# Four edits to a hybrid decoder block on eight cores: order of the first SSM loads, place of the first tile's norm, split first weight load, chunk-wise first down product

## The chip, the cores and the metric

The kernel runs on the 8 cores of one Trainium2 chip. Every core runs the same program on its own 2 of the 16 sequences (4096 tokens of width 1024); the cores exchange nothing. The metric is the device time of the slowest core in microseconds (us). Each core has five engines with a queue each, which run in order and wait for each other through semaphores: PE (TensorE, matmuls and transposes), ACT (ScalarE), DVE (VectorE), POOL (GpSimd) and SP (SyncE, which here only issues DMAs; its queue stands as SPq in the rows).

## What is computed

```python
h = rmsnorm(x, norm_mix_g)
proj = h @ w_in                       # q, k, v (12 heads of 64), u (512), two gates (2 x 1024)
q, k = partial_rope(q, pos), partial_rope(k, pos)
# three groups of 4 heads: (window, dilation) = (128,1), (512,4), (2048,16)
# banded causal attention per group, groups merged by a softmax over their log-sum-exp
attn_d = attn @ w_attn_out
ssm_out = s5_branch(u, ...)           # 32 groups x 16 channels, diagonal complex SSM, 64 states,
                                      # gelu, then za * sigmoid(zb) with [za, zb] = y @ w_glu
x = x + (gate0 * attn_d + gate1 * ssm_out) @ w_out
h2 = rmsnorm(x, norm_ffn_g)
x = x + (silu(h2 @ w_ffn_gate) * (h2 @ w_ffn_up)) @ w_ffn_down     # inner width 2816
return rmsnorm(x, norm_final_g)
```

## The kernel before

The program is written out by hand for each engine; nothing schedules it. The order on an engine is the order in which the functions are called, and every wait is a `wait_ge` on a named semaphore. `q` is the sequence (0 or 1). Each sequence goes through stage B (attention, with the SSM scan woven in) and stage D (gates, merge, output product); then stage F, the FFN, takes both sequences in eight blocks of 512 tokens.

**Start of stage B.** Tiles of 128 tokens are loaded to `xst` (`sp_a`), their sum of squares and the root are made on ACT (`act_a`), DVE multiplies (`dve_a`, L520, writes `htm`), PE transposes `htm` (`pe_a`, L530), DVE copies the result to `h_fm` (`dve_a_evac`, L536). The attention has 48 blocks (index `ix`): `proj(ix)` makes q and k (L810, eight matmuls with the columns 0 to 511 of the weights) and then v (L816, columns 512 to 767) from `h_fm` and the weights `wg`; ACT copies them out (`evac`: L942, L944 for q and k, L950 for v), POOL applies the rotation (L1163 to L1167), PE transposes (`transp`, L828), DVE copies to `qkT` (`qkcopy`, L1033). `proj(1)` needs the second tile in `h_fm`, and its v part needs `qkT` of block 0, because these share a bank of PSUM. The weights are 128 x 6144 values, read as float32 and written as bfloat16 by one DMA that POOL issues (L1681), as soon as the first x tile is there.

On DVE and ACT the start also makes the powers of the SSM's transition (`dve_setup_powers`, L296 to L323; `act_setup_powers`, L270 to L278) and then, on DVE, the input matrices BX and BYs (`dve_setup_b`, L333 to L339). DVE does the powers, tile 0, tile 1, `dve_setup_b`, and then goes on with block 0.

**SSM matrices.** In blocks 2 to 27 of the first sequence, eight sets of SSM matrices are made (o = 0 to 7) and written by SP to a buffer in DRAM: `sp_mats_out` (L457 to L464, one part `mats` and one part `kpad`), then `sp_mats_toeplitz` (L475: 16 DMAs that read `kpad` in a shifted pattern and write the Toeplitz rows of the buffer). Set 7 is written out at SP's index 26 and its Toeplitz rows at index 27. The first reads back were all placed behind that: at index 27 `sp_c_first` waits for all Toeplitz rows, all `mats`, all `kpad` and the tables, and loads `matg` (the matrices of the first product, L767) and `tab` (tables, L774) of set 0; index 28 loads those of set 1; `maty` (the matrices of the second product, L779) of sets 0 and 1 follow at 29 and 30. At each index SP first stores a block's result (`att<-ob`, L1254) and loads one that a later block takes up (`st<-att`, L1262); DVE needs that `st` in block `ix`, four after SP's index. On PE, `pe_c` runs the first SSM product of set 0 (GS, L647) in block 30, that of set 1 in block 31, and the second product of set 0 (YO, L665 to L670) in block 32. GS of set 1 waits until DVE has multiplied both halves of set 0 by the tables (L730, L732).

**FFN.** In each block `pe_ffn` runs 22 pairs of gate and up products (L1645, L1650), 128 of the 2816 inner columns each; ACT and DVE turn them into `actb`. Then come eight down products (L1666), k = 0 to 7, of 22 matmuls each (tile `k // 2` of 128 tokens, output half `k % 2`), each adding up in one of three banks (k % 3); from k = 3 on a product waits until DVE has taken the bank (`o_sum`). Between them `pe_f_tr` transposes the next block's tiles (L1536). The down weights `wd` are 22 pieces of 128 rows, loaded by POOL (L1479) behind the gate and up weights: pieces 0 to 11 at once, 12 to 21 after the last output product of stage D. All count on one semaphore, `wdf_in`, and in the first block PE waits for all 22 before the first transposes and down product.

## Time and profile before

| | us |
|---|---|
| median of the 3 runs (2169.13, 2169.56, 2397.72) | 2169.56 |
| the profiled execution: device time | 2161.52 |
| the profiled execution: span of the slowest core (5), first to last instruction | 2160.0 |
| spans of all eight cores | 2146.1 to 2160.0 |
| PE busy in the span of core 5 | 1973.8 (91%) |
| DVE, ACT, POOL busy | 956.1, 904.1, 354.5 |

All durations come from the one profiled execution, on its slowest core. A row of a timeline gives the start in us from the start of the span, the duration, engine, source line, operation and tiles, and in brackets how long the engine had been idle and what ended that.

### The profile page before, as it was taken

How to read it: one execution, taken by the hardware profiler on the slowest of the kernel's cores; microseconds unless marked ns; L12 is line 12 of the kernel's file. 1: busy time of each engine (PE TensorE's matmuls, PEld its weight loads, DVE VectorE, ACT ScalarE, POOL GpSimd, SP SyncE). 2: the span in 40 equal slices, each digit the busy share in tenths (PEclk: the TensorE clock that was granted, in tenths of full speed). 3: DMA queues.
4: the chain of work that ended last, by engine and by line, in shares of the span. 5: the costliest groups of instructions: out<-in, count | busy, mean ns of one | idle time of the engine just before them, and what ended most of it. 6: DMA issues, size and time to landing. Idle time of an engine off the chain costs nothing.

```text
span 2160.0 us, 37358 instructions; the slowest of 8 cores (2146.1 to 2160.0 us)
## 1 busy us (share of the span) xinstructions
PE 1973.8 (91%) x11880; PEld 1040.1 (48%) x11880; DVE 956.1 (44%) x1986; ACT 904.1 (42%) x1752; POOL 354.5 (16%) x644
## 2 busy tenths in 40 slices
PE   4888658799999999869999998999999999999998
PEld 2555446544444667644444444444444444444443
DVE  5984647645554547854454322232323222222322
ACT  4666537725444655773243232232424242323311
POOL 1555635400001235640000200000000000000000
PEclk9999879899999999989999999999999999999999
DMA  6526457662333333675234792111111202020201
GB/s 182 144 72 146 119 144 209 159 125 89 117 127 100 98 88 110 163 159 117 79 117 111 147 196 78 46 69 49 59 59 39 78 20 98 20 98 16 82 1 59
DMA packets 81132, 215.50 MB, mean 100 GB/s; under 512 B 15408, under 2 KB 37168, under 8 KB 76720
## 3 DMA queue, kind: packets, MB, share of 16 engines
q1 hardware_dynamic: 73600, 166.45, 23.6%
q0 software_dynamic: 7344, 46.66, 12.9%
q8 instruction: 103, 1.69, 0.3%
q14 instruction: 85, 0.70, 0.1%
HBM read 205.48 MB, written 57.39 MB: 122 GB/s over the span
## 4 chain that ended last, share of the span: by engine, by line
PE 76%; DVE 6%; issue 5%; DMA 4%; ACT 4%; SPq 2%; POOL 1%; DVEq 0%; another core or an unknown queue 0%; ACTq 0%; POOLq 0%
PE bank L1666 14%; PE bank L1645 14%; PE bank L1650 14%; PE bank L1349 5%; PE bank L1354 5%; PE bank L1398 4%; PE bank L810 4%; PE bank L1375 2%; PE bank L1370 2%; PE bank L613 2%; PE bank L816 2%; PE bank L1365 1%; PE bank L859 1%; SPq L475 1%; DMA tab<-ssm_tab 1%
## 5 line engine op out<-in xcount | busy, mean ns | idle before, releaser
L1645 PE MATMUL bank<-h2fm,wgu 128*128 128x512 bf16 x1408 | 332.6, 379 | 1.2 <-DVE xres L1454 1.2
L1650 PE MATMUL bank<-h2fm,wgu 128*128 128x512 bf16 x1408 | 332.6, 379 | 0.0
L1623 DVE TENSOR_TENSOR actb<-silu,bank 128x512 bf16<-128x512 f32 x176 | 121.1, 688 | 426.0 <-PE bank L1650 412.3
L1666 PE MATMUL bank<-wd,actb 128*128 128x512 bf16 x1408 | 309.6, 380 | 0.0
L1585 ACT ACTIVATE silu<-bank 128x512 f32<-128x512 f32 x176 | 105.2, 598 | 407.1 <-PE bank L1645 405.7
L1645 PEld LDWEIGHTS bank<-h2fm,wgu 128*128 128x128 bf16 x1408 | 137.7, 98 | 167.5 <-issue 1.6
L1650 PEld LDWEIGHTS bank<-h2fm,wgu 128*128 128x128 bf16 x1408 | 137.8, 98 | 166.1
L1666 PEld LDWEIGHTS bank<-wd,actb 128*128 128x128 bf16 x1408 | 136.9, 98 | 160.2 <-issue 1.3
L810 PE MATMUL bank<-wg,h_fm 128*128 128x512 bf16 x768 | 193.1, 397 | 4.4 <-DMA wg<-wqkv 3.1
L960 ACT ACTIVATE prob<-bank,ob 128x256 bf16<-128x256 f32 (+1 forms) x384 | 136.9, 430 | 118.8 <-DVE ob L1053 93.7
L1510 ACT ACTIVATE junkf<-xr 128x1024 bf16<-128x1024 f32 x32 | 33.8, 1058 | 226.6 <-DVE xr L1603 226.6
L1349 PE MATMUL bank<-h_fm,dpw 128*128 128x512 bf16 x512 | 124.4, 387 | 0.9 <-ACT sA L1413 0.9
L810 PEld LDWEIGHTS bank<-wg,h_fm 128*128 128x128 bf16 x768 | 87.8, 122 | 70.7 <-issue 17.6
L1354 PE MATMUL bank<-h_fm,dpw 128*128 128x512 bf16 x512 | 121.3, 380 | 0.0
L816 PE MATMUL bank<-wg,h_fm 128*128 128x256 bf16 x768 | 102.7, 278 | 19.4 <-DVE qkT L1033 19.4
L816 PEld LDWEIGHTS bank<-wg,h_fm 128*128 128x128 bf16 x768 | 83.0, 120 | 47.5 <-issue 30.8
L1603 DVE TENSOR_TENSOR xr<-bank,xr 128x512 f32<-128x512 f32 x64 | 44.2, 690 | 137.6 <-PE bank L1666 137.5
L1398 PE MATMUL bank<-wos,mrg 128*128 128x512 bf16 x384 | 89.2, 395 | 10.2 <-DVE xres L1454 10.2
L1053 DVE CUSTOM_DVE_ANT_0 bank<-bank,smask,st 128x128 f32<-128x128 f32 (+1 forms) x256 | 87.4, 403 | 21.5 <-PE bank L848 13.3
L1163 POOL TENSOR_TENSOR rp<-q,ropec 128x128 f32<-128x128 f32 x96 | 61.3, 638 | 208.4 <-ACT qktm L944 207.1
L1436 DVE TENSOR_TENSOR sE<-sE,bank 128x512 f32<-128x512 f32 x64 | 44.0, 688 | 93.8 <-ACT sE L1417 93.8
L1413 ACT ACTIVATE sA<-bank 128x512 f32<-128x512 f32 x64 | 38.3, 598 | 101.2 <-PE bank L1349 101.0
(194 smaller groups left out, 2845.5 us busy)
## 6 DMA issues: line engine op xcount, KB each, us to landing
xst<-x SPq DMA_DIRECT2D x32, 512.0 KB, 6.7
xres<-x SPq DMA_DIRECT2D x32, 512.0 KB, 5.1
x1buf<-xres SPq DMA_DIRECT2D x32, 512.0 KB, 3.6
xf<-x1buf SPq DMA_DIRECT2D x32, 512.0 KB, 4.3
xr<-x1buf SPq DMA_DIRECT2D x32, 512.0 KB, 3.3
out<-xr SPq DMA_DIRECT2D x32, 512.0 KB, 2.6
maty<-ssm_mats SPq DMA_DIRECT2D x16, 896.0 KB, 6.3
dpw<-wdp POOLq DMA_DIRECT2D x8, 1664.0 KB, 14.9
```

Source lines behind the costliest of these rows:

```text
L810: ins = e.matmul(bQK[:, :], lhsT=hblk[:, kc, :], rhs=W3[:, kc, 0:512], start=kc == 0, stop=kc == 7)
L816: ins = e.matmul(bV, lhsT=hblk[:, kc, :], rhs=W3[:, kc, 512:768], start=kc == 0, stop=kc == 7)
L960: ins = e.activation(out=prob[ix % 2][:, h * 256:(h + 1) * 256][:, cols], in_=bS2[par][:, (h // 2) * 256:(h // 2 + 1) * 256][:, cols], fun ...
L1053: ins = e.tensor_tensor_reduce(out=seen, in0=seen, in1=smask[:, lo:256], scale=-0.125, scalar=first, op0=ALU.add, op1=ALU.min, accum_out=o ...
L1349: ins = e.matmul(bG0[:, :], lhsT=W[:, kc, cs], rhs=H3[:, kc, tsl], start=kc == 0, stop=kc == 7)
L1354: ins = e.matmul(bG1[:, :], lhsT=W[:, 8 + kc, cs], rhs=H3[:, kc, tsl], start=kc == 0, stop=kc == 7)
L1398: ins = e.matmul(bO[half][:, :], lhsT=MG3[:, kc, i * 128:(i + 1) * 128], rhs=WO3[:, kc, half * 512:(half + 1) * 512], start=kc == 0, stop= ...
L1585: e.activation(out=silu[m % 2][:], in_=banks[m % 2][:, :], func=AF.Silu).then_inc(sg["f_silu"], 1)
L1623: e.tensor_tensor(out=AC3[:, c, :], in0=silu[m % 2][:], in1=banks[2 + m % 2][:, :], op=ALU.mult).then_inc(sg["f_act"], 1)
L1645: ins = e.matmul(banks[m % 2][:, :], lhsT=W[:, kc, cs], rhs=H2[:, kc, :], start=kc == 0, stop=kc == 7)
L1650: ins = e.matmul(banks[2 + m % 2][:, :], lhsT=W[:, 8 + kc, cs], rhs=H2[:, kc, :], start=kc == 0, stop=kc == 7)
L1666: ins = e.matmul(bF[k % 3][:, :], lhsT=AC3[:, c, i * 128:(i + 1) * 128], rhs=WDF[c][:, half * 512:(half + 1) * 512], start=c == 0, stop=c ...
```

## The change

Four places are edited.

1. **First SSM loads.** `sp_c_first` is gone. `matg` of sets 0 and 1 is loaded at SP's indices 25 and 26, `tab` at 27 and 28, `maty` at 29 and 30. The waits are split: the first `matg` waits for the `mats` of sets 0 to 6 and for the last use of what it overwrites; the first `tab` waits for the `mats` and `kpad` of set 7 and the tables; only the first `maty` waits for the Toeplitz rows. For the second sequence the order stays as it was.
2. **Tile 0.** ACT makes the root of tile 0 between the exponentials and the sines of the powers; DVE norms and copies tile 0 before it multiplies the sines. Behind the powers DVE norms tile 1, then makes BX and BYs, then copies tile 1 out.
3. **First weights.** The first load of `wg` becomes two DMAs: columns 0 to 511 of each of the eight row groups (q and k), then columns 512 to 767 (v), on a semaphore of its own that the first v product waits for.
4. **First down product.** In the first FFN block the products k = 0, 1, 2 are made together: for each of the 22 weight pieces three matmuls, one into each bank. PE waits for pieces 0 to 11, before piece 12 for 12 to 16, before piece 17 for 17 to 21, on three semaphores. The transposes of the next block's first tile now stand ahead of the wait for the weights.

```diff
--- before.py
+++ after.py
@@ -271,6 +271,7 @@
             e.wait_ge(sg["s_mag"], 1)
             e.activation(out=r16[:], in_=lrdt[:], func=AF.Exp, scale=16.0)
             e.activation(out=MAG[:], in_=MAG[:], func=AF.Exp)
+            act_a(e, 0)
             e.wait_ge(sg["s_ang"], 1)
             e.activation(out=PI[:], in_=ANG[:], func=AF.Sin, scale=6.2831845)
             e.activation(out=KT[:], in_=ANG[:], func=AF.Abs).then_inc(sg["s_func"], 1)
@@ -305,6 +306,9 @@
             step(e.tensor_tensor(out=w2[:], in0=li, in1=li, op=ALU.mult))
             step(e.tensor_tensor(out=w1[:], in0=w1[:], in1=w2[:], op=ALU.add))
             step(e.reciprocal(out=w3[:], in_=w1[:]))
+            e.wait_ge(sg["ident_in"], 32)
+            dve_a(e, 0)
+            dve_a_evac(e, 0)
             e.wait_ge(sg["s_func"], 3)
             step(e.tensor_tensor(out=PR[:], in0=PR[:], in1=MAG[:], op=ALU.mult))
             step(e.tensor_tensor(out=PI[:], in0=PI[:], in1=MAG[:], op=ALU.mult))
@@ -755,10 +759,7 @@
         def sp_c_gs(e, q, o):
             n = q * 8 + o
             if q == 0 and o == 0:
-                e.wait_ge(sg["s_toep_out"], 8 * 256)
-                e.wait_ge(sg["s_mats_out"], 8 * 64)
-                e.wait_ge(sg["s_kpad_out"], 8 * 64)
-                e.wait_ge(sg["s_tab_out"], 64)
+                e.wait_ge(sg["s_mats_out"], 7 * 64)
                 e.wait_ge(sg["s_e"], 8)
                 e.wait_ge(sg["s_q"], 8)
                 e.wait_ge(sg["s_mtr"], 8)
@@ -768,12 +769,18 @@
 
         def sp_c_tab(e, q, o):
             n = q * 8 + o
+            if q == 0 and o == 0:
+                e.wait_ge(sg["s_mats_out"], 8 * 64)
+                e.wait_ge(sg["s_kpad_out"], 8 * 64)
+                e.wait_ge(sg["s_tab_out"], 64)
             if o >= 2:
                 e.wait_ge(sg["c_p"], 2 * (n - 1))
             for k in range(2):
                 e.dma_start(out=tab[o % 2][k][:], in_=ssm_tab[k, :, o * 512:(o + 1) * 512]).then_inc(sg[f"tabs{o % 2}_in"], 16)
 
         def sp_c_y(e, q, o):
+            if q == 0 and o == 0:
+                e.wait_ge(sg["s_toep_out"], 8 * 256)
             if o >= 2:
                 e.wait_ge(sg["c_y"], 2 * (q * 8 + o - 1))
             e.dma_start(out=maty[o % 2][:], in_=ssm_mats[o][:, MAT_M3:MAT_W]).then_inc(sg[f"maty{o % 2}_in"], 16)
@@ -787,12 +794,8 @@
                 if MY_AT[q][o] == ix:
                     sp_c_y(e, q, o)
 
-        def sp_c_first(e, q):
-            e.wait_ge(sg["a_normed"], 16 * (q + 1))
-            sp_c_gs(e, q, 0)
-            sp_c_tab(e, q, 0)
-
-        C_FIRST = [{28: (sp_c_gs, 1), 29: (sp_c_y, 0), 30: (sp_c_y, 1)}, {7: (sp_c_gs, 1), 8: (sp_c_y, 0), 10: (sp_c_y, 1)}]
+        C_FIRST = [{25: ((sp_c_gs, 0),), 26: ((sp_c_gs, 1),), 27: ((sp_c_tab, 0),), 28: ((sp_c_tab, 1),), 29: ((sp_c_y, 0),), 30: ((sp_c_y, 1),)},
+                   {6: ((sp_c_gs, 0), (sp_c_tab, 0)), 7: ((sp_c_gs, 1), (sp_c_tab, 1)), 8: ((sp_c_y, 0),), 10: ((sp_c_y, 1),)}]
 
 
         def pe_b(e, q):
@@ -812,6 +815,8 @@
                 if ix >= 1:
                     e.wait_ge(sg["b_evac"], n)
                     e.wait_ge(sg["b_qkT"], N0 + max(ix - 1, 1))
+                if q == 0 and ix == 0:
+                    e.wait_ge(sg["wg0v_in"], 16)
                 for kc in range(8):
                     ins = e.matmul(bV, lhsT=hblk[:, kc, :], rhs=W3[:, kc, 512:768], start=kc == 0, stop=kc == 7)
                 ins.then_inc(sg["b_proj"], 1)
@@ -982,7 +987,6 @@
 
             if q == 0:
                 act_setup_powers(e)
-                act_a(e, 0)
                 act_a(e, 1)
             for k_ in range(3):
                 evac(k_)
@@ -1095,11 +1099,9 @@
 
             if q == 0:
                 dve_setup_powers(e)
-                e.wait_ge(sg["ident_in"], 32)
-                for t in range(2):
-                    dve_a(e, t)
-                    dve_a_evac(e, t)
+                dve_a(e, 1)
                 dve_setup_b(e)
+                dve_a_evac(e, 1)
             qkcopy(0)
             if q == 0:
                 for t in range(2, 4):
@@ -1264,13 +1266,11 @@
                     if ix + 11 < 16:
                         sp_a(e, ix + 11)
                     sp_setup_out(e, ix)
-                if ix == (27, 6)[q]:
-                    sp_c_first(e, q)
                 if ix in C_FIRST[q]:
-                    load, o = C_FIRST[q][ix]
-                    load(e, q, o)
-                    if load == sp_c_gs:
-                        sp_c_tab(e, q, o)
+                    if C_FIRST[q][ix][0] == (sp_c_gs, 0):
+                        e.wait_ge(sg["a_normed"], 16 * (q + 1))
+                    for load, o in C_FIRST[q][ix]:
+                        load(e, q, o)
                 sp_c(e, q, ix)
 
         def sp_setup_out(e, ix):
@@ -1476,7 +1476,7 @@
             e.dma_start(out=WGUt[i][:], in_=wgu[i]).then_inc(sg[f"wgu{i % 5}_in"], 16)
 
         def load_wd(e, c):
-            e.dma_start(out=WDF[c][:], in_=wfd[c * 128:(c + 1) * 128, :]).then_inc(sg["wdf_in"], 16)
+            e.dma_start(out=WDF[c][:], in_=wfd[c * 128:(c + 1) * 128, :]).then_inc(sg["wdf_in" if c < 12 else "wdf_mid_in" if c < 17 else "wdf_end_in"], 16)
 
         def pool_f(e):
             load_wgu(e, 0)
@@ -1650,13 +1650,30 @@
                         ins = e.matmul(banks[2 + m % 2][:, :], lhsT=W[:, 8 + kc, cs], rhs=H2[:, kc, :], start=kc == 0, stop=kc == 7)
                     ins.then_inc(sg["f_up"], 1)
                 if blk == 0:
-                    e.wait_ge(sg["wdf_in"], 16 * NFC)
+                    pe_f_tr(e, 4)
+                    for c in range(NFC):
+                        if c in (0, 20, 21):
+                            e.wait_ge(sg["f_act"], max(c, 19) + 1)
+                        if c == 0:
+                            e.wait_ge(sg["wdf_in"], 16 * 12)
+                        if c == 12:
+                            e.wait_ge(sg["wdf_mid_in"], 16 * 5)
+                        if c == 17:
+                            e.wait_ge(sg["wdf_end_in"], 16 * 5)
+                        for k in range(3):
+                            i, half = k // 2, k % 2
+                            ins = e.matmul(bF[k][:, :], lhsT=AC3[:, c, i * 128:(i + 1) * 128], rhs=WDF[c][:, half * 512:(half + 1) * 512],
+                                           start=c == 0, stop=c == NFC - 1)
+                            if c == NFC - 1:
+                                ins.then_inc(sg["f_down"], 1)
                 for i in range(4):
                     n = 4 * blk + i
-                    if more:
+                    if more and n >= 1:
                         pe_f_tr(e, 4 * (blk + 1) + i)
                     for half in range(2):
                         k = 2 * n + half
+                        if k < 3:
+                            continue
                         if k >= 3:
                             e.wait_ge(sg["o_sum"], k - 2)
                         for c in range(NFC):
@@ -1678,7 +1695,9 @@
 
         def pool_all(e):
             e.wait_ge(sg["a_x0_in"], 16)
-            e.dma_start(out=wqs[0][:], in_=wqkv[0]).then_inc(sg["wg0_in"], 16)
+            w0 = wqkv[0].rearrange("p (k c) -> p k c", k=8)
+            e.dma_start(out=W3s[0][:, :, 0:512], in_=w0[:, :, 0:512]).then_inc(sg["wg0_in"], 16)
+            e.dma_start(out=W3s[0][:, :, 512:768], in_=w0[:, :, 512:768]).then_inc(sg["wg0v_in"], 16)
             pool_b(e, 0)
             pool_d(e, 0)
             e.dma_start(out=wqs[0][:], in_=wqkv[0]).then_inc(sg["wg0_in"], 16)
```

On DVE, at the start of the program, this stands before between the end of the powers and block 0 (`htm` with a number is a buffer of the normed tile, `fms` the last result of the powers, `t`, BX, BYs belong to `dve_setup_b`):

```order
L323 TENSOR_SCALAR fms<-w_107,cst 128x32 [waits s_step]
L520 SCALAR_TENSOR_TENSOR htm_50<-xst_46,rs,gain 128x1024 [waits s_step,ident_in,a_root]
L536 COPY h_fm<-bank 128x8x128 [waits a_tr]
L520 SCALAR_TENSOR_TENSOR htm_51<-xst_47,rs,gain 128x1024 [waits a_root]
L536 COPY h_fm<-bank 128x8x128 [waits a_tr]
L333 TENSOR_TENSOR t_101<-s_bs,fre 128x512 [waits s_b_in]
L334 TENSOR_TENSOR t_102<-s_bs,fms 128x512 [waits s_step]
L335 TENSOR_TENSOR BX<-t_101,t_102 128x512 [waits s_step]
L336 TENSOR_TENSOR t_101<-s_bs,fre 128x512 [waits s_step]
L337 TENSOR_TENSOR t_102<-s_bs,fms 128x512 [waits s_step]
L338 MEMSET BX 128x16 [waits s_step]
L339 TENSOR_TENSOR BYs<-t_101,t_102 128x512 [waits s_step]
L1033 COPY qkT_64<-bank 128x512 [waits s_powers,b_tr]
```

and this now (first the place in the middle of the powers where tile 0 stands, then what follows the powers):

```order
L308 RECIPROCAL w_109<-w_107 128x32 [waits s_step]
L524 SCALAR_TENSOR_TENSOR htm_50<-xst_46,rs,gain 128x1024 [waits s_step,ident_in,a_root]
L540 COPY h_fm<-bank 128x8x128 [waits a_tr]
L313 TENSOR_TENSOR PR<-PR,MAG 128x544 [waits s_func]
```

```order
L327 TENSOR_SCALAR fms<-w_107,cst 128x32 [waits s_step]
L524 SCALAR_TENSOR_TENSOR htm_51<-xst_47,rs,gain 128x1024 [waits s_step,a_root]
L337 TENSOR_TENSOR t_101<-s_bs,fre 128x512 [waits s_b_in]
L338 TENSOR_TENSOR t_102<-s_bs,fms 128x512 [waits s_step]
L339 TENSOR_TENSOR BX<-t_101,t_102 128x512 [waits s_step]
L340 TENSOR_TENSOR t_101<-s_bs,fre 128x512 [waits s_step]
L341 TENSOR_TENSOR t_102<-s_bs,fms 128x512 [waits s_step]
L342 MEMSET BX 128x16 [waits s_step]
L343 TENSOR_TENSOR BYs<-t_101,t_102 128x512 [waits s_step]
L540 COPY h_fm<-bank 128x8x128 [waits s_powers,a_tr]
L1037 COPY qkT_64<-bank 128x512 [waits b_tr]
```

Tile 0's two instructions have moved up by 14, ahead of the products with the sines, and tile 1's copy has moved behind BX and BYs.

On SP, from the Toeplitz rows of set 6 (index 25) to the first `maty`, this stands before:

```order
L1254 DMA att<-ob_74 128x264 [waits b_fold]
L1262 DMA st_88<-att 128x264 [waits ob0_out,ob1_out,ob2_out,ob3_out,b_mult]
L475 DMA ssm_mats<-kpad 16x4x128 [waits s_kpad_out,s_pad_out]
L475 DMA ssm_mats<-kpad 16x4x128 x7
L475 DMA ssm_mats<-kpad 16x4x256 x8
L767 DMA matg_152<-ssm_mats 128x1536 [waits a_normed,s_toep_out,s_mats_out,s_kpad_out,s_tab_out,s_e,s_q,s_mtr]
L774 DMA tab_145<-ssm_tab 128x512
L774 DMA tab_146<-ssm_tab 128x512
L1254 DMA att<-ob_71 128x264 [waits b_fold]
L1262 DMA st_85<-att 128x264 [waits ob0_out,ob1_out,ob2_out,ob3_out,b_mult]
L767 DMA matg_153<-ssm_mats 128x1536
L774 DMA tab_147<-ssm_tab 128x512
L774 DMA tab_148<-ssm_tab 128x512
L1254 DMA att<-ob_72 128x264 [waits b_fold]
L1262 DMA st_86<-att 128x264 [waits ob0_out,ob1_out,ob2_out,ob3_out,b_mult]
L779 DMA maty_154<-ssm_mats 128x3584
```

and now, from the same Toeplitz rows on:

```order
L479 DMA ssm_mats<-kpad 16x4x256 x8
L768 DMA matg_152<-ssm_mats 128x1536 [waits a_normed,s_mats_out,s_e,s_q,s_mtr]
L1256 DMA att<-ob_73 128x264 [waits b_fold]
L1264 DMA st_87<-att 128x264 [waits ob0_out,ob1_out,ob2_out,ob3_out,b_mult]
L461 DMA ssm_mats<-MOa_132 128x1536 [waits s_m01,s_m3]
L462 DMA ssm_mats<-MOb_134 128x1024
L464 DMA ssm_mats<-MOb_134 64x1024
L465 DMA ssm_mats<-MOb_134 64x1024
L468 DMA kpad<-KB 16x256 [waits s_kdve]
L468 DMA kpad<-KB 16x256 x3
L768 DMA matg_153<-ssm_mats 128x1536
```

```order
L479 DMA ssm_mats<-kpad 16x4x256 x8
L779 DMA tab_145<-ssm_tab 128x512 [waits s_mats_out,s_kpad_out,s_tab_out]
L779 DMA tab_146<-ssm_tab 128x512
L1256 DMA att<-ob_71 128x264 [waits b_fold]
L1264 DMA st_85<-att 128x264 [waits ob0_out,ob1_out,ob2_out,ob3_out,b_mult]
L779 DMA tab_147<-ssm_tab 128x512
L779 DMA tab_148<-ssm_tab 128x512
L1256 DMA att<-ob_72 128x264 [waits b_fold]
L1264 DMA st_86<-att 128x264 [waits ob0_out,ob1_out,ob2_out,ob3_out,b_mult]
L786 DMA maty_154<-ssm_mats 128x3584 [waits s_toep_out]
```

The loads of `matg` have moved ahead of the last 16 Toeplitz DMAs, and the wait for these (`s_toep_out`) now stands at `maty`.

On PE, at the end of the first FFN block's gate and up products, before:

```order
L1650 MATMUL bank<-h2fm,wgu_182 128x512 x7
L1536 MATMUL bank<-identb,h2tm_211 128x128 [waits wdf_in,f_normed,f_evac]
L1536 MATMUL bank<-identb,h2tm_211 128x128 x7
L1666 MATMUL bank<-wd_183,actb 128x512 [waits f_act]
L1666 MATMUL bank<-wd_184,actb 128x512
L1666 MATMUL bank<-wd_185,actb 128x512
L1666 MATMUL bank<-wd_186,actb 128x512
L1666 MATMUL bank<-wd_187,actb 128x512
```

and now:

```order
L1650 MATMUL bank<-h2fm,wgu_182 128x512 x7
L1536 MATMUL bank<-identb,h2tm_211 128x128 [waits f_normed,f_evac]
L1536 MATMUL bank<-identb,h2tm_211 128x128 x7
L1665 MATMUL bank<-wd_183,actb 128x512 [waits f_act,wdf_in]
L1665 MATMUL bank<-wd_183,actb 128x512 x2
L1665 MATMUL bank<-wd_184,actb 128x512 x3
```

```order
L1665 MATMUL bank<-wd_199,actb 128x512 x3
L1665 MATMUL bank<-wd_200,actb 128x512 [waits wdf_end_in]
L1665 MATMUL bank<-wd_200,actb 128x512 x2
L1665 MATMUL bank<-wd_201,actb 128x512 x3
L1665 MATMUL bank<-wd_202,actb 128x512 x3
L1665 MATMUL bank<-wd_203,actb 128x512 [waits f_act]
L1665 MATMUL bank<-wd_203,actb 128x512 x2
L1665 MATMUL bank<-wd_204,actb 128x512 [waits f_act]
L1665 MATMUL bank<-wd_204,actb 128x512 x2
L1536 MATMUL bank<-identb,h2tm_212 128x128 [waits f_normed,f_evac]
L1536 MATMUL bank<-identb,h2tm_212 128x128 x7
L1683 MATMUL bank<-wd_183,actb 128x512 [waits o_sum]
```

The transposes (L1536) wait for no weights any more, and the first 66 matmuls go piece by piece, three at a time.

## Rows read from the trace of the kernel before

**Rows 1.** Page, part 5: costliest groups; count, then busy us, mean ns of one, idle

```profile
L1666 PE MATMUL bank<-wd,actb 128*128 128x512 bf16 x1408 | 309.6, 380 | 0.0
```

**Rows 2.** Timeline of PE, the start

```profile
24.15 3.57 PE L810 MATMUL bank<-wg,h_fm 128*128 128x512 bf16 x8 [3.13 <-DMA wg<-wqkv]
...
31.01 1.89 PE L810 MATMUL bank<-wg,h_fm 128*128 128x512 bf16 x8
36.31 1.86 PE L816 MATMUL bank<-wg,h_fm 128*128 128x256 bf16 x8 [3.42 <-DVE qkT L1033]
```

**Rows 3.** Timeline of DVE, the start

```profile
11.23 0.35 DVE L307 RECIPROCAL w<-w 128x32 f32<-128x32 f32 x1
12.71 0.73 DVE L309 TENSOR_TENSOR PR<-PR,MAG 128x544 f32<-128x544 f32 x1 [1.12 <-ACT PR L278]
...
18.07 0.24 DVE L323 TENSOR_SCALAR fms<-w,cst 128x32 f32<-128x32 f32 x1
...
21.74 1.28 DVE L520 SCALAR_TENSOR_TENSOR htm<-xst,rs,gain 128x1024 bf16<-128x1024 f32 x1
29.96 0.69 DVE L536 COPY h_fm<-bank 128x1024 bf16<-128x1024 bf16 x1 [6.95 <-PE bank L530]
...
34.76 0.82 DVE L339 TENSOR_TENSOR BYs<-t,t 128x512 f32<-128x512 f32 x1
```

**Rows 4.** Timeline of ACT, the start

```profile
6.43 0.64 ACT L273 ACTIVATE MAG<-MAG 128x544 f32<-128x544 f32 x1
...
12.51 1.04 ACT L506 ACTIVATE junk<-xst 128x1024 bf16<-128x1024 f32 x1
...
13.72 1.28 ACT L511 ACT_TABLE_LOAD   x1
```

**Rows 5.** DMA view: issues of 0 to 45 us (count, size, median us to landing)

```profile
wg<-wqkv POOLq DMA_DIRECT2D x1, 1536.0 KB, 16.6
```

**Rows 6.** Tile view of wg, whole span: times to landing

```profile
DMA to landing us min/median/max: 11.9/15.2/36.2
```

**Rows 7.** Timeline of PE around the first SSM products

```profile
307.18 1.86 PE L647 MATMUL bank<-U,matg 128*128 128x128 bf16 x16 [16.13 <-DMA matg<-ssm_mats]
...
314.49 1.06 PE L647 MATMUL bank<-U,matg 128*128 128x128 bf16 x16
...
319.73 0.27 PE L665 MATMUL bank<-maty,U 128*128 128x256 bf16 x1
```

**Rows 8.** Timeline of SP's queue around the last Toeplitz rows

```profile
289.91 9.93 SPq L475 DMA_DIRECT2D ssm_mats<-kpad  x16
302.13 0.33 SPq L767 DMA_DIRECT2D matg<-ssm_mats  x1
302.51 0.90 SPq L774 DMA_DIRECT2D tab<-ssm_tab  x2
...
311.17 0.43 SPq L779 DMA_DIRECT2D maty<-ssm_mats  x1
```

**Rows 9.** Timeline of DVE: the first product with the tables

```profile
312.73 0.68 DVE L730 TENSOR_TENSOR m<-bank,tab 128x512 f32<-128x512 f32 x1
```

**Rows 10.** Tile view of tab: its DMAs' times to landing

```profile
DMA to landing us min/median/max: 3.2/5.8/18.3
```

**Rows 11.** Tile view of maty: its DMAs' times to landing

```profile
DMA to landing us min/median/max: 4.8/6.3/17.3
```

**Rows 12.** Timeline of PE at the first down products

```profile
1303.14 1.01 PE L1536 MATMUL bank<-identb,h2tm 128*128 128x128 bf16 x8 [5.92 <-DMA wd<-wfd]
1303.95 10.60 PE L1666 MATMUL bank<-wd,actb 128*128 128x512 bf16 x44
...
1314.83 9.66 PE L1666 MATMUL bank<-wd,actb 128*128 128x512 bf16 x44
```

**Rows 13.** Tile view of wd: issues (first and last start) and times to landing

```profile
L1479 POOL DMA_DIRECT2D wd<-wfd x22: 537/633/723, 1225.4 to 1236.3; - x22
...
DMA to landing us min/median/max: 39.8/53.2/66.5
```

## The prediction

> **What bounds the kernel now.** I read the page first, then the waits of PE, the engine that is busy for 91% of the span. Its costliest groups are matmuls of 128x512 outputs that follow each other without a pause; for the down products the page shows 380 ns for one, busy time 309.6 us for 1408 of them and no idle time before them [rows 1]. So 220 ns of PE per matmul is the pace there (309.6 / 1408), and the FFN gives nothing beyond its one pause. Work of PE is not changed by the edits; what they can give back is time in which PE stands still. The waits of PE have three such places, and each was then read in the timelines of the engines around it: the start, up to the second v product at 36.31 [rows 2]; a pause of 16.13 us ahead of the first SSM product at 307.18 [rows 7]; and one of 5.92 us ahead of the first down product [rows 12].
>
> **The start (edits 2 and 3).** Before, PE begins the first q/k product at 24.15, when the weights land [rows 2]; they were issued at about 7.4 and took 16.6 us [rows 5]. The second q/k product starts at 31.01 and the second v product at 36.31, which waits for `qkT` of block 0 [rows 2]. DVE could not write `qkT` earlier, because tile 1's copy at 29.96 came first, and then BX and BYs up to 34.76 + 0.82 = 35.58 [rows 3]. This v product is what the start is worth: everything behind it on PE follows in order.
>
> Now the new order, by the old durations. ACT has finished MAG at 6.43 + 0.64 = 7.07; the square of tile 0 takes 1.04 and a table load 1.28 [rows 4], and with the two small steps the root is there at about 10.2. DVE comes to it at 11.23 + 0.35 = 11.58 [rows 3], so this costs DVE no wait. Norm 1.28, transposes on the idle PE about 1.3, copy 0.69: tile 0 is in `h_fm` at 14.9. The sines start later by a tile (3.1 us with the load) and end near 13.5: hidden behind tile 0's copy. ACT pays one more table load, 1.28, under the same cover; without it, it would be on the path. The rest of the powers takes 12.71 to 18.31 before [rows 3], 5.6 us, so it ends at 20.5; tile 1's norm (1.28) at 21.8; BX and BYs, 30.6 to 35.6 before, 5.0 us, at 26.9; tile 1's copy 27.6. The second q/k product could start at 27.7, `qkT` is there at 28.1, and the second v product would start at 29.5: 6.8 us before 36.31.
>
> That is the upper end, and the weights decide whether it is reached. The first v product now waits for the second piece, and behind it on PE stand tile 1's transposes. Adding v (1.9), transposes (0.6), copy (0.7), q/k (1.7) and 0.2 of hand-over, the second v product starts 5.1 us after the second piece lands, if that is after 24.4. All the weights together took 16.6 us while x tiles shared the queues. At the same pace two thirds are there after some 11.7 us, at 19.1, and the rest at 24.0; the 6.8 us hold. The pieces have eight times as many rows to copy, each a third or two thirds of 1/8 of the old row, and no row of this trace has a POOL load cut in this way. Also tile 4 is requested some 7 us earlier now and takes its share. The bounds are the shortest and the longest load of `wg` in the trace, 11.9 and 36.2 us [rows 6]; the nearest is the same load in the same place, 16.6. I take 2 us later than that for the second piece, 26, which puts the second v product at 31.1: a gain of 5.2 us, from 3.2 (second piece at 28) to 6.8.
>
> The Trainium skill, in "DMA: Bandwidth & Descriptors", section "Queues, rings and completion order", says that a DMA engine takes turns between the queues that have work and changes over only after a packet. By that rule smaller rows on POOL's queue would give it a smaller share beside the x tiles on SP's, and this is the first rival below.
>
> Further on, I take this lead as kept: the x tiles, the stores and the later weights are all issued after waits for work that moves with it. No row shows a stop at a fixed time.
>
> **First SSM loads (edit 1).** Before, SP issues the last 16 Toeplitz DMAs from 289.91 for 9.93 us, waits until they have landed, and issues `matg` at 302.13; PE gets it at 307.18 [rows 7, 8]. Now `matg` of set 0 goes out before that, near 283, so PE starts the first SSM product as soon as it comes to it, 307.18 - 16.13 = 291.05. But this is not the gain: the SSM product of set 1 waits until DVE has multiplied by `tab`, and `tab` still stands behind the Toeplitz DMAs in SP's queue. Two `matg` issues now stand ahead of these, 0.4 each, so they end at 299.84 + 0.8 = 300.6; the wait for the landing, 2.3 us up to 302.13, is not in front of `tab` any more. Its two DMAs take 0.90 to issue [rows 8], so 301.5, and 3.2 to 5.8 us to land [rows 10]; I take 4, as fewer loads go out with it. At 305.5 DVE starts the first product with `tab`, which stood at 312.73 with 0.68 [rows 9]: 7.2 us earlier. Both products take 1.4, and the SSM product of set 1 starts near 307.0 against 314.49 [rows 7]: 7.4 us. Queued behind `tab` on SP are the store and load of a block, 1.1, then `tab` of set 1, and again 1.1; `maty` goes out near 304.9 instead of 311.17 and lands 6.3 later [rows 11], at 311.2. PE wants it at 319.73 - 7.4 = 312.3 [rows 7], so it is just hidden; with 1.1 us more it would be the next to be late. The `st` for block 30 is 0.4 later by the `matg` ahead of it, and DVE waits for that one; I take it off: 7.0 us, from 4 (`tab` at 5.8 and `maty` 2 us late) to 8.2 (`tab` at 3.2).
>
> **First down product (edit 4).** Before, PE stops at 1303.14 - 5.92 = 1297.2, and the third product (k = 2) starts at 1314.83 as the first of 44 matmuls in 9.66 us [rows 12], so it is done at 1319.6: 22.4 us. The 44 before it took 10.60 [rows 12], 0.9 more, since the first ones behind the pause were slower, and the transposes 1.01. Now: transposes 0.45, 66 matmuls at 0.216 (9.5 / 44), 14.3, and the second transposes 0.45, 15.2 in all. That is 7.2 us less. The weights land between 1225.4 + 39.8 = 1265.2 and 1236.3 + 66.5 = 1302.8 [rows 13], 1.8 us apart; piece 11 at 1285 and piece 16 at 1294 are there when PE comes at 1297.7, and PE reaches piece 17 after 51 matmuls, at 1308.7, 6 us after the last. The loads are issued after waits for stage D, so they move with it. New is that all three banks are full at about the same time: the fourth product waits for DVE's addition into the first (0.7 and the hand-over), with two matmuls and the transposes, 0.9 us, beside it. I take 0.2 off: 7.0 us, from 6.0 to 7.2 while a matmul costs the same when the bank changes each time. The trace has no such run of 128x512 matmuls. Below nothing: if each one had to end before the next, 0.380 [rows 1] instead of 0.216, the 66 would cost 10.8 more.
>
> **Sum.** 5.2 + 7.0 + 7.0 = 19.2 us. The profiled execution took 2161.5 (span 2160.0), so it would be 2142.3. The median of the runs, 2169.56, is 8 us above that execution; I apply the difference to it: 2150.4.
>
> **The rivals.**
> - The second piece of the weights lands late, at 28 to 31. For it: the finer rows and tile 4's earlier request. Against: the bytes and the queues are the same. At 29.6 the start gives 1.6 us instead of 5.2, and the time is 2154.0. By the skill's rule above it would be this case.
> - The SSM wait moves to the tables or to `maty`, because everything that was held back lands together. For it: `maty` has only 1.1 us to spare and has taken up to 17.3 [rows 11]. Against: the loads are spread over SP's indices. Edit 1 then gives 3 us: 2154.4.
> - The start's lead is lost before block 30, in a wait that does not move with it. No row speaks for one; the time would be 2155.6.
> - Changing banks makes the down product dearer, 0.380 for each: 2150.4 + 10.8 = 2161.2.
> - Slower than before: the second piece lands as late as the worst `wg` load, 36.2 us after its issue near 8.1, at 44.3 [rows 6]. The second v product starts at 49.4 instead of 36.31, the start loses 13.1, the other two give 14.0, which is 2168.7; it decides for slower from 45.2 on. Against it: that load ran beside other work, and here 16.6 was measured with the queues full. The worst case of the edit is thus about no change, a little beyond it is slower.
>
> **How the numbers follow.** Forecast (all three within their bounds, 13.2 to 22.2 together, mostly 17 to 21) 0.60; weights late 0.17; SSM wait moved 0.11; lead lost 0.06; banks 0.03; slower 0.03. The time predicted is 2150.4. The range goes from 2144 (6.8 + 8.2 + 7.2 = 22.2 gives 2147.4, and 3 us for what the same program differs from one measurement to another) to 2158 (the first three rivals, and two of them partly together); the last two are left out. A measurement of this kernel tells about 2% (43 us) from no change; none of the cases comes near it, so within 2% has 0.97, faster 0.01, slower 0.02.
>
> **What would show it.** In the profile after: the first q/k product starts near 20 and the second v product near 31; PE's wait for the first weights is at v, not at q/k; the 16 us wait ahead of the first SSM product is gone, and a wait of PE for DVE's product with `tab` of 7 to 8 us stands ahead of the second; DVE waits for `tab` until 5 us or so behind its issue; PE has no wait at `wd`, and 66 matmuls take 14.3 us. I would be wrong above all if `wg` of the start lands after 28, if `maty` gets a wait of PE, or if the 66 take 20 us or more.

## The result, and the profile after

The median of six runs is 2151.91 us, and 2169.35 us for six runs of the kernel before; the ratio is 0.9934, 95% interval [0.9917, 0.9950]. That is 14.3 us less (10.8 to 18.0), within 2%. In one of the six runs after and in two of the six before, part of the cores ran in a slower state; every ratio here leaves such runs out, and without them the two medians are 2151.5 and 2167.2 us.

The profiled execution took 2152.29 us (span 2150.8 on core 2, all cores 2131.3 to 2150.8). Core 2 is now the slowest, before it was core 5. The cores run the same program and differ by more than a term of the sum, so a place in the program is also given as the **mean over the eight cores** of its start in the timelines (one profiled execution of each kernel):

| mean start over 8 cores, us | before | after | gained so far |
|---|---|---|---|
| second v product | 36.95 | 38.69 | -1.7 |
| second SSM product (set 1) | 312.27 | 307.04 | 5.2 |
| first product with `maty` | 317.84 | 314.56 | 3.3 |
| first gate product of the FFN | 1214.4 | 1210.2 | 4.2 |
| first down matmul | 1296.5 | 1286.7 | 9.8 |
| mean of the eight spans | 2153.3 | 2142.0 | 11.3 |

The page, part 5, shows the two waits that are left of the attention's products:

```profile
L813 PE MATMUL bank<-wg,h_fm 128*128 128x512 bf16 x768 | 192.9, 396 | 13.1 <-DMA wg<-wqkv 11.1
L821 PE MATMUL bank<-wg,h_fm 128*128 128x256 bf16 x768 | 101.8, 276 | 19.4 <-DVE qkT L1037 15.8
```

**The start.** The timeline of PE on core 2, against [rows 2]:

```profile
26.93 3.57 PE L813 MATMUL bank<-wg,h_fm 128*128 128x512 bf16 x8 [11.13 <-DMA wg<-wqkv]
34.11 1.86 PE L821 MATMUL bank<-wg,h_fm 128*128 128x256 bf16 x8 [3.60 <-DMA wg<-wqkv]
...
37.98 1.89 PE L813 MATMUL bank<-wg,h_fm 128*128 128x512 bf16 x8 [0.73 <-DVE h_fm L540]
39.71 1.04 PE L821 MATMUL bank<-wg,h_fm 128*128 128x256 bf16 x8
```

The first product waits longer than before (26.93 against 24.15), and the first v product stops again, until 34.11. The transfers, in the DMA view of 0 to 45 us (size, us from issue to landing), against 16.6 for the whole in [rows 5]:

```profile
wg<-wqkv POOLq DMA_DIRECT2D x1, 1024.0 KB, 18.9
wg<-wqkv POOLq DMA_DIRECT2D x1, 512.0 KB, 25.0
```

Over the eight cores the first piece took 17.9 to 20.3 us and the second 20.2 to 25.3, and the second v product starts at 34.7 and 35.1 on the two cores with the quickest second piece, at 38.2 to 41.3 on the others. What the edit should do on DVE did happen. Its timeline, against [rows 3]:

```profile
13.36 1.28 DVE L524 SCALAR_TENSOR_TENSOR htm<-xst,rs,gain 128x1024 bf16<-128x1024 f32 x1 [0.26 <-DVE w L308]
...
15.91 0.69 DVE L540 COPY h_fm<-bank 128x1024 bf16<-128x1024 bf16 x1 [1.26 <-PE bank L534]
...
27.86 0.69 DVE L343 TENSOR_TENSOR BYs<-t,t 128x512 f32<-128x512 f32 x1
36.93 0.69 DVE L540 COPY h_fm<-bank 128x1024 bf16<-128x1024 bf16 x1 [8.38 <-PE bank L534]
```

Tile 0 is there at 16.6 and BYs at 28.6 (35.6 before; 14.9 and 26.9 were predicted, and the powers began 1.9 us later on this core, at 7.04 instead of 5.18); then DVE stands still for 8.38 us, since tile 1's transposes are queued on PE behind the v product that waits for its weights. On ACT the additional table load that I had counted did not occur: the root of tile 0 ran on the table of the exponentials, and the loads stand at 5.42, 11.04 and 15.49.

**The first SSM loads.** The 16 us wait of [rows 7] is gone; PE waits ahead of the second SSM product and, newly, for `maty`:

```profile
293.68 1.91 PE L651 MATMUL bank<-U,matg 128*128 128x128 bf16 x16
...
309.52 1.87 PE L651 MATMUL bank<-U,matg 128*128 128x128 bf16 x16 [9.51 <-DVE m L736]
...
317.98 0.27 PE L669 MATMUL bank<-maty,U 128*128 128x256 bf16 x1 [1.68 <-DMA maty<-ssm_mats]
```

The queue of SP and DVE's first product with the tables, against [rows 8, 9]:

```profile
292.75 10.87 SPq L479 DMA_DIRECT2D ssm_mats<-kpad  x16
303.83 0.89 SPq L779 DMA_DIRECT2D tab<-ssm_tab  x2
...
308.28 0.43 SPq L786 DMA_DIRECT2D maty<-ssm_mats  x1
```

```profile
308.09 0.69 DVE L734 TENSOR_TENSOR m<-bank,tab 128x512 f32<-128x512 f32 x1 [8.74 <-DMA tab<-ssm_tab]
```

The windows view behind that wait (us, busy time and count of PE, PEld, DVE, ACT and POOL, granted clock, DMA share, GB/s) has a granted clock of 0.50; in the kernel before it stands at 1.00 from 314 to 316 (core 5):

```profile
310.00:312.00 2.00, 2.00 (x26) 1.80 (x23) 1.55 (x5) 0.00 (x0) 0.15 (x1) 0.50 0.95 200
```

**The first down product.** The wait of 5.92 us and the slow 44 of [rows 12] have become

```profile
1295.02 0.61 PE L1536 MATMUL bank<-identb,h2tm 128*128 128x128 bf16 x8
1295.46 14.41 PE L1665 MATMUL bank<-wd,actb 128*128 128x512 bf16 x66
1309.71 0.61 PE L1536 MATMUL bank<-identb,h2tm 128*128 128x128 bf16 x8
1310.38 4.91 PE L1683 MATMUL bank<-wd,actb 128*128 128x512 bf16 x22
```

with no wait at all: 66 matmuls in 14.4 us, 0.218 each although the bank changes every time. (22 matmuls in a single bank take 4.91 us, 0.223 each.)

### The profile page after: what moved, and what is told of

Same layout as the page of the kernel before. It is cut to its first block, busy times and chain, and to the rows that moved or that the text cites. A ratio compares the mean times of both kernels' runs of the same rounds, so it can differ in the third digit from the quotient of the medians.

```text
span 2150.8 us, 37363 instructions; the slowest of 8 cores (2131.3 to 2150.8 us)
## 1 busy us (share of the span) xinstructions
PE 1970.3 (92%) x11880; PEld 1038.7 (48%) x11880; DVE 956.5 (44%) x1986; ACT 902.8 (42%) x1752; POOL 355.9 (17%) x645
## 3 DMA queue, kind: packets, MB, share of 16 engines
q0 software_dynamic: 9280, 46.66, 13.3%
## 4 chain that ended last, share of the span: by engine, by line
PE 76%; DMA 5%; DVE 5%; issue 5%; ACT 4%; SPq 2%; POOL 1%; DVEq 0%; ACTq 0%; POOLq 0%
PE bank L1645 14%; PE bank L1650 14%; PE bank L1683 13%; PE bank L1349 5%; PE bank L1354 5%; PE bank L1398 4%; PE bank L813 4%; PE bank L617 2%; PE bank L1375 2%; PE bank L1370 2%; PE bank L821 2%; PE bank L1365 1%; DMA wg<-wqkv 1%; SPq L479 1%; PE bank L864 1%
## 5 line engine op out<-in xcount | busy, mean ns | idle before, releaser
L1683 PE MATMUL bank<-wd,actb 128*128 128x512 bf16 x1342 | 294.2, 379 | 0.1
L1683 PEld LDWEIGHTS bank<-wd,actb 128*128 128x128 bf16 x1342 | 130.1, 98 | 152.2 <-issue 0.2
L1413 ACT ACTIVATE sA<-bank 128x512 f32<-128x512 f32 x64 | 38.2, 597 | 100.9 <-PE bank L1349 100.7
```

The lines of the kernel that those rows point to most:

```text
L1683: ins = e.matmul(bF[k % 3][:, :], lhsT=AC3[:, c, i * 128:(i + 1) * 128], rhs=WDF[c][:, half * 512:(half + 1) * 512], start=c == 0, stop=c ...
```

## The experiments

Each row gives the ratio to the kernel before (runs on the same chip) with its interval, and from the one profile of each kernel the means over its eight cores (us). V1 is the second v product, YO0 the first product with `maty`, F the first gate product, W the first down matmul.

| kernel | ratio | V1 | YO0 | F | W | mean span |
|---|---|---|---|---|---|---|
| before | 1 | 36.95 | 317.84 | 1214.4 | 1296.5 | 2153.3 |
| the change | 0.9934 [0.9917, 0.9950] | 38.69 | 314.56 | 1210.2 | 1286.7 | 2142.0 |
| e9, the same again | 0.9935 [0.9916, 0.9953] | 36.94 | 311.74 | 1207.7 | 1284.1 | 2139.4 |
| e1, weights in one DMA | 0.9923 [0.9909, 0.9937] | 34.06 | 310.44 | 1206.9 | 1283.3 | 2138.6 |
| e2, two pieces of long rows | 0.9935 [0.9910, 0.9959] | 33.51 | 311.25 | 1208.3 | 1284.7 | 2140.0 |
| e3, tile 4 requested later | 0.9918 [0.9904, 0.9931] | 33.54 | 310.73 | 1207.9 | 1284.3 | 2139.6 |
| e4, before + edit 3 | 1.0007 [0.9996, 1.0019] | 41.59 | 322.69 | 1218.6 | 1302.3 | 2159.1 |
| e5, before + edit 1 | 0.9968 [0.9955, 0.9981] | 37.20 | 314.44 | 1208.2 | 1290.6 | 2147.7 |
| e6, before + edit 2 | 0.9982 [0.9968, 0.9996] | 33.24 | 314.20 | 1212.9 | 1295.9 | 2153.1 |
| e7, before + edit 4 | 0.9954 [0.9935, 0.9974] | 36.34 | 318.02 | 1214.9 | 1291.4 | 2146.7 |
| e8, e1 + tables ahead of Toeplitz | 0.9912 [0.9892, 0.9931] | 33.24 | 308.42 | 1207.0 | 1283.4 | 2138.7 |
| e10, e1 + PE kept busy | 0.9913 [0.9899, 0.9927] | 32.77 | 308.01 | 1205.1 | 1281.6 | 2136.9 |
| e11, e8 + Toeplitz in four | 0.9898 [0.9879, 0.9918] | 33.14 | 301.06 | 1199.4 | 1275.8 | 2131.1 |
| e12, e11 + PE kept busy | 0.9896 [0.9877, 0.9915] | 32.97 | 299.73 | 1197.8 | 1274.2 | 2129.6 |

**The two pieces of the weights: e1 to e4.** The theory was that the finer rows and tile 4's earlier request make the second piece late, and that without the pieces the start gives what DVE's new order allows. e1 undoes edit 3:

```diff
...
-            e.dma_start(out=W3s[0][:, :, 0:512], in_=w0[:, :, 0:512]).then_inc(sg["wg0_in"], 16)
-            e.dma_start(out=W3s[0][:, :, 512:768], in_=w0[:, :, 512:768]).then_inc(sg["wg0v_in"], 16)
+            e.dma_start(out=wqs[0][:], in_=wqkv[0]).then_inc(sg["wg0_in"], 16)
```

> The changed kernel with the first weights in one DMA again (edits 1, 2 and 4 stay). Theory A, the short rows of the two pieces make POOL's load lose its share of the DMA engines: the one DMA lands 16 to 18.5 us after its issue as in the kernel before, the second v product starts near 33 us on the cores where it was 38 to 41 with the pieces, and the time is 4 to 6 us below the changed kernel's. Theory B, the load is late because tile 4 and the rest are requested earlier: it lands 19 us or more after its issue, the second v product starts at 36 or later, and the time is within 2 us of the changed kernel's.

PE's start, core 6 (the slowest):

```profile
26.37 3.38 PE L813 MATMUL bank<-wg,h_fm 128*128 128x512 bf16 x8 [10.86 <-DMA wg<-wqkv]
29.58 1.04 PE L819 MATMUL bank<-wg,h_fm 128*128 128x256 bf16 x8
...
32.94 1.89 PE L813 MATMUL bank<-wg,h_fm 128*128 128x512 bf16 x8
34.67 1.04 PE L819 MATMUL bank<-wg,h_fm 128*128 128x256 bf16 x8
```

The whole load lands 17.1 to 17.9 us after its issue on all eight cores, no later than the first two thirds alone in the changed kernel (17.9 to 20.3). The second v product is 4.6 us earlier in the mean, as theory A had it; against e9, a second profile of the changed kernel, it is 2.9.

e2 keeps two pieces, but the host lays the q and k columns of a row ahead of the v columns, so a row of a piece is one run of 8 KB or 4 KB instead of eight of 1 KB or 512 B:

```diff
...
+            e.dma_start(out=wqs[0][:, 0:4096], in_=wqkv[0][:, 0:4096]).then_inc(sg["wg0_in"], 16)
+            e.dma_start(out=wqs[0][:, 4096:6144], in_=wqkv[0][:, 4096:6144]).then_inc(sg["wg0v_in"], 16)
```

> The changed kernel, still two pieces, but the weights lie in DRAM and in the tile as all q/k columns and then all v columns of a row, so that each piece is one run of 16 KB (8 KB) per partition. Theory A: the first piece lands 11 to 14 us after its issue, the second 16 to 18, the second v product starts at 29 to 32 us, and the time is 6 to 8 us below the changed kernel's and 2 us below that with one DMA. Theory B: both pieces land as late as in the changed kernel (18.9 and 25 us after issue), and the time is the same.

Now the pieces land after 13.8 to 14.7 and 17.2 to 18.1 us. Here they are on core 4, and PE's start on it:

```profile
wg<-wqkv POOLq DMA_DIRECT2D x1, 1024.0 KB, 14.0
wg<-wqkv POOLq DMA_DIRECT2D x1, 512.0 KB, 17.9
```

```profile
22.58 3.57 PE L814 MATMUL bank<-wg,h_fm 128*128 128x512 bf16 x8 [6.40 <-DMA wg<-wqkv]
27.10 1.86 PE L822 MATMUL bank<-wg,h_fm 128*128 128x256 bf16 x8 [0.95 <-DMA wg<-wqkv]
...
30.97 3.57 PE L814 MATMUL bank<-wg,h_fm 128*128 128x512 bf16 x8 [0.66 <-DVE h_fm L541]
34.34 1.54 PE L822 MATMUL bank<-wg,h_fm 128*128 128x256 bf16 x8
```

The first product is 3.5 us earlier than in e1 (means 22.13 and 25.61), and the second v product only 0.6. On this core three products run at half pace (3.57 / 8 = 0.45 us per 512-column matmul, 1.86 / 8 = 0.23 per 256-column one) where e1 has one. PE's work is broken into shorter stretches here; that this is the cause no run shows. The landings are theory A's, but the second v product is later than its 29 to 32, and the ratio is not lower than that of e1.

e3 keeps the short rows and holds tile 4's load until two tiles are normed, as it was before the change:

```diff
-                e.wait_ge(sg["a_normed"], n - 3)
+                e.wait_ge(sg["a_normed"], max(n - 3, 2))
```

> The changed kernel with tile 4's load held back until tile 1 is normed, as late as before the change; the split with short rows stays. Theory A: the second piece still lands 23 us or more after its issue, the second v product stays at 38 or later on most cores. Theory B: the second piece lands 18 to 20 us after its issue and the second v product starts near 32 us, the time 4 to 6 us lower.

The pieces land after 16.2 to 17.3 and 18.8 to 20.6 us, and V1 falls to 33.54. This is what theory B had forecast for e3, so the short rows are not the whole cause. Tile 4 is issued at 23.5 to 24.9 here, against 14.7 to 15.9 in the changed kernel. SP's queue with tiles 4 and 5, in the changed kernel and in e3 (core 2 of both):

```profile
14.73 9.43 SPq L504 DMA_DIRECT2D xst<-x  x2
```

```profile
24.13 0.81 SPq L504 DMA_DIRECT2D xst<-x  x2
```

So short rows alone cost the second piece 1 to 3 us against the long ones, and tile 4 beside them costs up to 5 more. Beside one DMA tile 4 costs nothing that shows: the load takes 17.1 to 17.9 us in e1, with tile 4 early, and 16.0 to 18.3 in the kernel before, with tile 4 late. e4 puts the pieces into the kernel before:

```diff
...
-            e.dma_start(out=wqs[0][:], in_=wqkv[0]).then_inc(sg["wg0_in"], 16)
...
+            e.dma_start(out=W3s[0][:, :, 0:512], in_=w0[:, :, 0:512]).then_inc(sg["wg0_in"], 16)
+            e.dma_start(out=W3s[0][:, :, 512:768], in_=w0[:, :, 512:768]).then_inc(sg["wg0v_in"], 16)
```

> The kernel before with only the split of the first weights (edit 3 alone, short rows). Theory A: the pieces land 18 to 19 and 23 to 25 us after issue, the first q/k product starts at 26 to 27 us, the second v product at 39 to 42, and the time is 3 to 5 us above the kernel before. Theory B: the pieces land no later than the one DMA did (12 and 17 us), and the time is the same as before or 1 us lower.

The second piece takes 19.7 to 25.4 us, V1 rises by 4.6 us and YO0 by 4.9; the time does not fall (1.0007, where 3 to 5 us more were expected). Tile 4 goes out at 19.8 to 22.0 there, while the second piece is still on its way. On the three cores where it goes out last (21.5 to 22.0) the piece takes 19.7 to 21.8 us, on the other five (19.8 to 21.2) 24.4 to 25.4. So the late landing goes with the place of tile 4 here too; whether other loads of SP's queue would do the same was not tried. By the ratios no form of the split is shown to beat one DMA.

**The other edits alone: e5 to e7.** Each is the kernel before with one edit of the change. e5 has the new order of the first SSM loads with its split waits:

```diff
...
-        C_FIRST = [{28: (sp_c_gs, 1), 29: (sp_c_y, 0), 30: (sp_c_y, 1)}, {7: (sp_c_gs, 1), 8: (sp_c_y, 0), 10: (sp_c_y, 1)}]
+        C_FIRST = [{25: ((sp_c_gs, 0),), 26: ((sp_c_gs, 1),), 27: ((sp_c_tab, 0),), 28: ((sp_c_tab, 1),), 29: ((sp_c_y, 0),), 30: ((sp_c_y, 1),)},
...
```

> The kernel before with only the new order of the first SSM loads (edit 1 alone). As predicted: the 16 us wait ahead of the first SSM product is gone, PE waits 8 to 10 us for DVE ahead of the second one, the second starts 5 to 7 us earlier than before counted from the first v products, and the time is 4 to 7 us lower. Rival, the wait only moves on to maty: a wait of PE of 2 us or more stands at the first L669-type product (second product of set 0), and the time is 0 to 3 us lower.

e6 has tile 0 within the powers, on ACT and DVE:

```diff
+            act_a(e, 0)
             e.wait_ge(sg["s_ang"], 1)
...
+            dve_a(e, 0)
+            dve_a_evac(e, 0)
             e.wait_ge(sg["s_func"], 3)
...
```

> The kernel before with only tile 0 normed within the powers (edit 2 alone, one weight DMA). As predicted: the second v product starts 3 us earlier than before (33 to 34 against 36 to 38), since the weights land at the same time, and the time is 2 to 4 us lower. Rival, the lead is lost before block 30: the second v product is earlier but the first SSM product starts within 1 us of before.

e7 has the first down products by weight pieces:

```diff
+                    for c in range(NFC):
...
+                        for k in range(3):
...
```

> The kernel before with only the chunk-wise first down product (edit 4 alone). As predicted: no wait at wd, the 66 matmuls take 14.3 us and the time is 6 to 7.5 us lower. Rival, changing banks costs: the 66 take 20 us or more and the time is within 2 us of before.

By the ratios they give 6.9 us (4.1 to 9.8), 3.9 (0.9 to 6.9) and 10.0 (5.6 to 14.1), and edit 3 alone -1.5 (-4.1 to 0.9). All four together give 19.3, where the whole gave 14.3 (10.8 to 18.0) and without edit 3 16.7 (13.7 to 19.7); the intervals cover the difference, and I claim no interaction from it. By the traces, edit 2 moves V1 by 3.7 us, edit 1 the stretch from V1 to YO0 by 3.6, edit 4 the stretch from F to W by 5.6. The 10.0 of edit 4 lies above the 6 to 7.5 that was expected, which its interval holds.

**What comes behind the tables: e8 and e11.** In e1 PE still waited 11.2 us (core 6) for DVE's product with `tab`. e8 issues the tables of sets 0 and 1 and the first `maty` ahead of set 7's Toeplitz rows; the wait for all Toeplitz rows moves to the `maty` of set 7, the only one that reads those.

```diff
+                    if ix == 27:
+                        sp_c_tab(e, q, 0)
+                        sp_c_y(e, q, 0)
+                        sp_c_tab(e, q, 1)
                     sp_setup_out(e, ix)
...
```

> The changed kernel with one weight DMA, and with tab of sets 0 and 1 and maty of set 0 issued at SP's index 27 ahead of the last 16 Toeplitz DMAs (maty of set 0 needs the Toeplitz rows of set 0 only, so it waits for the first seven sets). If what is left of the SSM wait is SP's queue, as I hold: PE's 9 to 10 us wait ahead of the second SSM product falls below 3 us, and the time is 5 to 9 us below that of the same kernel without this move (2147.6). Rival, the loads then collide with the st load of block 31 and the Toeplitz writes behind them: the wait moves to DVE's st, and the time is within 2 us of 2147.6.

The second SSM product is 8.1 us earlier than in e1 (means 295.12 and 303.25), YO0 only 2.0, and F not at all. The rival of this run came true, and the 5 to 9 us did not: by the ratios it is 2.4 us, which the intervals do not tell from nothing. SP's queue and DVE show why (core 2):

```profile
291.62 12.02 SPq L479 DMA_DIRECT2D ssm_mats<-kpad  x16
303.76 0.51 SPq L1256 DMA_DIRECT2D att<-ob  x1
304.93 0.32 SPq L1264 DMA_DIRECT2D st<-att  x1
```

```profile
307.85 0.36 DVE L1057 CUSTOM_DVE_ANT_0 bank<-bank,smask,st 128x128 f32<-128x128 f32 x1 [6.84 <-DMA st<-att]
```

The next block's `st` stands behind the 16 issues. In e1 the same load was issued behind the 16 too (at 301.37 on core 6), hidden under the wait for `tab`. e11 issues the 16 in fours, over SP's indices 27 to 30:

```diff
...
-            if ix in TOEP_AT:
+            if ix in TOEP_AT and TOEP_AT[ix] < 7:
                 sp_mats_toeplitz(e, TOEP_AT[ix])
+            if ix in (27, 28, 29, 30):
+                sp_mats_toeplitz(e, 7, range(4 * (ix - 27), 4 * (ix - 26)))
...
```

> The changed kernel with the first weights in one DMA; the tables and maty of set 0 and the tables of set 1 issued ahead of the last Toeplitz rows, and these 16 DMAs dealt out over four blocks, four to a block. Theory: in the version with the early tables PE's wait for the second SSM product fell from 11.2 to 1.9 us, but the next block's state load stood behind the 12.0 us in which SP issued the 16 DMAs, and DVE waited 6.8 us for it. Dealt out, the state load goes out within 4 us, that wait goes too, and the first maty product starts near 304 to 306 instead of 311 to 314: ratio 0.988 to 0.991. Rival (the DMA queue is full there anyway, and the bytes decide): the wait moves to the st loads or to maty, the first maty product starts at 308 to 311, and the ratio is 0.991 to 0.993.

```profile
300.43 0.36 DVE L1057 CUSTOM_DVE_ANT_0 bank<-bank,smask,st 128x128 f32<-128x128 f32 x1 [1.17 <-DMA st<-att]
```

The wait is down to 1.17 us (core 0; 1.18 on core 2), PE has no wait for `maty` on any core, YO0 comes at 301.06 in the mean, 9.4 us before e1, and 7.5 of it are left at F. The ratio, 0.9898, is inside what this theory gave, and YO0 earlier than its 304 to 306.

**The changed kernel again, and PE kept busy: e9, e10, e12.** e9 is the changed kernel without an edit.

> The changed kernel again, on the same chip and against the same runs of the kernel before as the two others here. Theory (the two pieces with short rows land at 20 to 25 us and hold the start back): its ratio is above that of the kernel with the weights in one DMA, which was 0.9923 [0.9909, 0.9937], by about the 3 to 4 us that separate the second v products (38.7 and 34.1 in the means over the cores): 0.9935 to 0.995, a lower bound of its interval above 0.993. Rival (the pieces cost nothing in the end, since later waits take up the difference): 0.9915 to 0.993.

V1 is 36.94 this time, with five cores near 34 to 36: where the second piece lands varies from one execution to the next (20.7 to 25.7 us). The ratio stayed, and its lower end is 0.9916, not above 0.993; that e1 is faster is seen at V1 on the cores, while the ratios of whole programs do not separate them. e10 is e1 with 120 extra 128x128 matmuls while PE waits for the weights:

```diff
+                if q == 0 and ix == 0:
+                    for j in range(120):
+                        e.matmul(bQK[:, 0:128], lhsT=identb[:], rhs=hblk[:, j % 8, :], start=True, stop=True)
...
```

> The changed kernel with the first weights in one DMA, and 120 extra 128x128 matmuls of tile 0 ahead of the first q/k product, in the time in which PE would stand still until the weights land (their result is overwritten). Theory (the first q/k product takes 3.4 us, 0.43 for each matmul, because PE stood still before it, and the granted clock is the lower one): with PE at work it takes 1.7 to 1.9 and the first v product follows at once, so the second v product starts 1.5 to 2 us earlier than 34.1, near 32.3, and the ratio is some 0.0007 lower. Rival (the matmuls run at half pace because the weights or the bank are new, or a late transfer is beside them): the q/k product takes 3.4 again. If the extra matmuls themselves stay at the half pace throughout, they take 13 us instead of some 8 and delay the product to about 30; that would be a third outcome.

PE's start on core 3, and the windows view there:

```profile
16.49 8.43 PE L811 MATMUL bank<-h_fm,identb 128*128 128x128 bf16 x120 [0.94 <-DVE h_fm L540]
24.76 1.89 PE L816 MATMUL bank<-wg,h_fm 128*128 128x512 bf16 x8
...
30.42 3.38 PE L816 MATMUL bank<-wg,h_fm 128*128 128x512 bf16 x8
33.64 1.04 PE L822 MATMUL bank<-wg,h_fm 128*128 128x256 bf16 x8
```

```profile
30.00:32.00 2.00, 1.99 (x8) 0.90 (x9) 1.32 (x2) 0.00 (x0) 0.00 (x0) 0.52 1.01 283
```

The first product takes 1.89 instead of 3.38 us, but the second, behind a pause of 2.0 us, takes 3.38 at a granted clock of 0.52, the lower level of 1.2 GHz. V1 moves by 1.3 us. More was not to be had this way: by issue and time to landing the weights were there 0.4 to 2.0 us before the first product on all eight cores, so the 120 matmuls held it back. e12 puts both into e11, with 36 more matmuls in that pause:

```diff
...
+                if q == 0 and ix == 0:
+                    for j in range(36):
+                        e.matmul(bPT[:, 0:128], lhsT=identb[:], rhs=tokv(0, H3)[:, j % 8, :], start=True, stop=True)
```

> The version with one weight DMA, early tables and the Toeplitz rows in four parts (0.9898 [0.9879, 0.9918]), with the 120 extra matmuls ahead of the first q/k product, which brought that from 3.4 to 1.9 us, and 36 more in the pause ahead of tile 0's q/k transposes, since the second q/k product still took 3.4 us at a granted clock of 0.52 behind that pause. Theory (PE's standing still makes the matmuls behind it slow): the second q/k product takes 1.7 to 1.9 too, and the second v product starts near 31.5 instead of 33.1; with this lead kept the ratio is near 0.989. Rival (the lead is taken up by later waits before the FFN, as where 0.7 us earlier at the start were not to be seen): the second v product starts at 31.5 as well, but the ratio stays at 0.990. If only the second product's place decides its pace, it takes 3.4 again and the second v product starts near 32.8.

```profile
29.11 2.17 PE L831 MATMUL bank<-h_fm,identb 128*128 128x128 bf16 x36
31.12 0.39 PE L839 MATMUL bank<-identb,qktm 128*128 128x128 bf16 x4
31.35 1.89 PE L818 MATMUL bank<-wg,h_fm 128*128 128x512 bf16 x8
```

Now both products run at full pace (core 1), as the theory had it. V1, though, is at 32.97, not at 31.5: the 120 end at about 26.07 on this core, where the weights, issued at 7.90, had landed after 17.3 us, at 25.2. So the extra matmuls held the first product back by 0.9 us here, and by 0.4 to 2.1 on seven of the eight cores. The ratio is that of e11 (0.9896 and 0.9898). e11 and e12 have the lowest ratios, and F comes 7.5 and 9.1 us earlier in them than in e1; their intervals still overlap those of e1, e8 and e10, and that one of the two is better than the other is not shown.

## Why the prediction came out where it did

The time, 2151.9 against 2150.4, agrees far better than the steps do, and that is luck. 19.2 us were forecast, 14.3 came by the ratio (10.8 to 18.0) and 11.3 in the mean of the spans. Summed as predicted, on its own profiled execution, the change should have come to 2142.3; it came to 2152.3, 10 us more. Against this stands the last step, "the median of the runs is 8 us above that execution; I apply the difference": the changed kernel's profiled execution lies 0.4 us above its median. The 8 us were about half a low profiled execution and half a high median: the 39 executions of the kernel before on which the ratios of the experiments rest go from 2160.2 to 2174.4 with a median of 2165.5, 4 us above the one and 4 below the other. The median of three was the higher of two that agree, since the third took 2397.72. Carried over, this difference made up for 8.4 of the 10.

- **Start, 5.2 us: failed.** The step was "I take 2 us later than that for the second piece, 26". It landed 25.0 us after an issue near 9, at 34.1, and both pieces together took 25 where one DMA takes 17. The first piece, forecast for 19.1, landed 18.9 us after 7.92, so PE still waited ahead of q/k and not at v alone. 5.1 us from the second piece to the second v product were predicted, 5.6 passed on this core (34.11 to 39.71) and 6.0 in the means. In the means the start lost 1.7 us (nothing in e9), later than the first rival's 28 to 31 allowed; the mechanism was in part that rival's, which had named both the finer rows and tile 4. e2 shows that the step was too large even with the piece on time: there it is in at 26.5 in the mean, and the second v product still starts at 33.5, a gain of 3.4, since it follows 7.0 us behind. Its second q/k product, counted with 1.7, takes 3.57 (core 4). The rule from the Trainium skill ("DMA: Bandwidth & Descriptors", "Queues, rings and completion order"), turns taken by packet, fits e1 to e4: short rows lose beside a tile load on SP's queue, long ones do not. The profile counts 144 packets on POOL's queue for the one DMA, 288 for the pieces of e2 and 2080 for those of short rows. No run counts the turns. The upper end of this step, 6.8 us from the new order on DVE, was not to be had either: e6 has 3.7 us at V1, since with the weights at 24.5 and the first product at 3.4 to 3.6 us the second v product can't come at 29.5. That the first product runs at half pace, visible in [rows 2] as 3.57, belonged in the formula: e10 shows it to be worth 1.5 on the product and 1.3 at V1.
- **First SSM loads, 7.0 us: the right size at one place, then partly lost.** From V1 to the second SSM product the means fall by 7.0 (275.3 to 268.3), as worked out, and `tab` took 4.3 us from the start of its first issue to its use (303.83 to 308.09), where 0.9 + 4 were counted. Then the second rival came in part: `maty`, "just hidden", is waited for on four of eight cores, 0.6 to 1.7 us. On these four it takes 8.9 to 9.8 us from issue to use, where 6.3 was counted; on core 2 it also goes out 3.4 us later than the 304.9 of the sum (308.28), behind a burst of Toeplitz issues of 10.87 us instead of 9.93. And the matmuls behind the 9.5 us pause run at a granted clock of 0.50, where before the second SSM product ran at the higher level (1.87 us for its 16 matmuls against 1.06 [rows 7]). V1 to YO0 falls by 5.0 (280.9 to 275.9), inside the 4 to 8.2. I had moved the pause and not the slow matmuls behind it.
- **First down product, 7.0 us: held.** 14.41 us for the 66 (14.3 predicted). From F to W the means fall by 5.7 (82.1 to 76.4), and from there to the start of the fourth product by 1.5 (16.5 to 14.9), so 7.2 in all. The change of banks costs nothing that shows.
- **Lead lost on the way: not as such.** Between YO0 and F the kernels of the table take 893.8 to 898.7 us, the kernel before 896.6, each from one profile. This scatter is as large as a term of the sum, so a single profile does not tell how much of a lead of 3 us arrives; e6 had 3.6 us at YO0 and 1.5 at F.

Put together: -1.7 + 5.0 + 7.2 = 10.5 us, against 11.3 in the mean of the spans and 9.2 between the two profiled executions. The same sum from the profile of e9 is 0.0 + 6.1 + 7.2 = 13.3, against 13.9 in the mean of its spans. So the two profiles of one kernel differ by 2.6 us, above all in where the second piece lands, and the 14.3 by ratio (from 10.8) is not at odds with either.

## What to carry to other kernels

A transfer cut in two so that its first part comes sooner should be cut into long rows. In short rows the first part took about as long as the whole, and the tail up to 8 us longer when a tile load of another queue ran beside it. Even with long rows the 3.5 us won at the first product shrank to 0.6 at the second v product. A wait that is removed uncovers the next thing in the same queue: behind `matg` stood `tab`, behind `tab` the `st` loads under 16 Toeplitz issues, and breaking up that burst brought the first product with `maty` 7.4 us forward, 9.4 with the earlier tables. And a forecast should be set against the median by the difference of several executions, not of one.

## What the runs showed of the hardware

- 1.5 MB of weights on POOL's queue beside the x tiles: 16.0 to 18.4 us as one DMA (all kernels that have it); 13.8 to 14.7 and 17.2 to 18.1 as two of 8 and 4 KB rows; 17.6 to 20.3 and 20.2 to 25.7 as two of 1 KB and 512 B rows with tile 4 beside them (both profiles), 16.2 to 17.3 and 18.8 to 20.6 with tile 4 after 23.5 (e3).
- 16 small DMA issues in a row kept SP's queue for 9.9 to 12.0 us; dealt out in fours they let the `st` load go earlier, and DVE's wait for it was 1.17 us (e11) instead of 6.84 (e8).
- PE behind a pause (10.9 us at the start of e1, 2.0 in e10) runs 512-column matmuls at 0.42 to 0.45 us instead of 0.22 to 0.24. In e1 and e2 the granted clock of those first products stands at 1.00 in the windows all the same, while behind later pauses it stands at 0.50 to 0.52; at the very start of the program the pace tells more than that column. 120 matmuls with no use ahead of the product bring it to full pace (1.89 us in e10 against 3.38 in e1). The Trainium skill ("TensorE: Matmul & The Clock Gate", "The HAM clock gate") ties the clock to how busy PE has recently been, with 1.2 and 2.4 GHz as the two levels; the paces of e10 and e12 agree with that.
